# A weighted one-hot made by VectorE alone, and lone dots moved between the blocks of a scatter

**Profiler page.** The page is one execution under the profiler, slowest core; times in us unless marked ns, Lnnn a source line. Parts: engine busy times, 40 slices in busy tenths (PEclk is TensorE's granted clock), DMA queues, the critical chain, the costliest instruction groups (busy, mean ns, idle before and its releaser), DMA issues. The chain is left out here.

```text
span 2327.5 us, 30806 instructions
## 1 busy us (share of the span) xinstructions
PE 2151.2 (92%) x11999; PEld 1919.5 (82%) x11999; DVE 1369.3 (59%) x2887; ACT 431.8 (19%) x1209; POOL 900.0 (39%) x810
## 2 busy tenths in 40 slices
PE   7899999769999999998989999999696998999994
PEld 5559999769999999994545546999595998999994
DVE  2537487769995555543123323757776998554546
ACT  1501211026640000000102210121113662000000
POOL 2001554567774334310021000154457776333332
PEclk9899999889999999998989999999898999999997
DMA  6230888678889999974442133098777888999995
GB/s 208 103 135 12 316 319 326 267 280 260 264 265 402 408 409 409 409 300 144 149 151 75 53 131 141 1 355 330 272 292 256 288 282 300 409 409 409 408 409 212
DMA packets 180384, 615.03 MB, mean 264 GB/s; under 512 B 19860, under 2 KB 21908, under 8 KB 179984
## 3 DMA queue, kind: packets, MB, share of 16 engines
q1 hardware_dynamic: 101392, 327.75, 37.5%
q0 software_dynamic: 78848, 285.31, 33.1%
HBM read 608.77 MB, written 4.22 MB: 263 GB/s over the span
## 5 line engine op out<-in xcount | busy, mean ns | idle before, releaser
L849 PE MATMUL bank<-x_transposed,expert_rows 128*128 128x208 f32 (+1 forms) x4096 | 711.7, 334 | 0.0
L878 PE MATMUL bank<-act,expert_rows 128*128 128x208 f32 (+1 forms) x4096 | 698.0, 334 | 11.7 <-DVE act L1551 11.4
L878 PEld LDWEIGHTS bank<-act,expert_rows 128*128 128x128 f32 x4096 | 697.1, 191 | 12.4 <-DVE act L1551 11.7
L849 PEld LDWEIGHTS bank<-x_transposed,expert_rows 128*128 128x128 f32 x4096 | 693.2, 191 | 0.3 <-issue 0.2
L1503 DVE SCALAR_TENSOR_TENSOR x_nat<-gathered_rows,gather_w,x_nat 128x1024 f32<-128x1024 f32 x256 | 328.8, 1284 | 298.9 <-DMA gathered_rows<-peer_v,gather_idx 298.0
L1495 DVE CUSTOM_DVE_ANT_0 gathered_rows<-gathered_rows,x_nat 128x1024 f32<-128x1024 f32 x256 | 329.7, 1297 | 194.8 <-DMA gathered_rows<-peer_u,gather_idx 194.3
L647 POOL DMA_INDIRECT gathered_rows<-peer_v,gather_idx x256 | 242.8, 948 | 392.4 <-DVE x_nat L1503 370.4
L647 POOL DMA_INDIRECT gathered_rows<-peer_u,gather_idx x256 | 266.6, 1041 | 227.9 <-DVE u_dot_x L1495 129.0
L632 POOL TENSOR_TENSOR hit<-hit,top_idx_f 128x1024 f32<-128x1024 f32 (+2 forms) x24 | 58.4, 2432 | 446.5 <-DVE hit L1468 446.5
L653 POOL TENSOR_TENSOR hot_a<-hot_a,slots_t 128x512 f32<-128x512 f32 x100 | 175.4, 1756 | 57.9 <-DVE hot_a L1541 57.8
L820 PE MATMUL bank<-x_transposed,peer_w_q 128*128 128x128 f32 (+2 forms) x1024 | 148.0, 305 | 3.7 <-ACT x_transposed L1025 3.7
(11 more groups left out here) (246 smaller groups left out, 1647.4 us busy)
## 6 DMA issues: line engine op xcount, KB each, us to landing
expert_rows<-peer_u_t SPq DMA_DIRECT2D x256, 512.0 KB, 5.1
expert_rows<-peer_v SPq DMA_DIRECT2D x256, 512.0 KB, 8.1
peer_w_q<-peer_w_q SPq DMA_DIRECT2D x8, 2048.0 KB, 18.0
fox_w_in<-fox_w_in SPq DMA_DIRECT2D x6, 2048.0 KB, 7.9
rg_w_in<-rg_w_in SPq DMA_DIRECT2D x4, 2048.0 KB, 17.3
rg_w_out<-rg_w_out SPq DMA_DIRECT2D x1, 4096.0 KB, 12.7
gathered_rows<-peer_u,gather_idx POOLq DMA_INDIRECT x256, 6.9
gathered_rows<-peer_v,gather_idx POOLq DMA_INDIRECT x256, 11.2
```

What stands on the lines that cost most here:

```text
L849: last = pe.matmul(ps(name, 128, 0, TDS[layer]), lhsT=EXP[slot][:, c * 128:c * 128 + 128], rhs=XT[:, c, N0:N0 + TDS[layer]], start=c == 0, ...
L878: last = pe.matmul(ps(name, 128, 0, TDS[layer]), lhsT=EXP[slot][:, c * 128:c * 128 + 128], rhs=ACTS[:, b, 0:TDS[layer]], start=b == 0, sto ...
```

**Timings so far.**

| what | before |
|---|---|
| time, median of 3 runs | 2334.38 us (2332.81 to 2340.89) |
| span of the profiled execution (the only time recorded for it) | 2327.5 us |
| TensorE busy | 2151.2 us (92%) |
| VectorE busy | 1369.3 us (59%) |
| GpSimd busy | 900.0 us (39%) |
| `hot_a` comparison, VectorE L1541 | 100 times, mean 769 ns |
| `hot_a` weighting, GpSimd L653 | 100 times, mean 1756 ns |
| `dot`, VectorE L1495 | 256 times, mean 1297 ns |
| layer 1: end of the fifth of the 16 lone dots (L1495) | 1760.4 us |
| layer 1: end of the copies of the transposed slots (ScalarE L1098, L1099) | 1764.1 us |
| 1820 to 1860 us, in the scatter of layer 1 | TensorE 40.00, VectorE 40.00, GpSimd 31.74 us busy |

**Computes.**

```python
def chunk(xb):
    q = (xb @ w_q).reshape(PEER_CHUNK, PEER_HEADS, D_KEY)
    s1 = jnp.einsum('thc,hkc->thk', q[..., :D_HALF], keys1)
    s2 = jnp.einsum('thc,hkc->thk', q[..., D_HALF:], keys2)
    v1, i1 = lax.top_k(s1, PEER_TOPK)
    v2, i2 = lax.top_k(s2, PEER_TOPK)
    cand = (v1[..., :, None] + v2[..., None, :]).reshape(PEER_CHUNK, PEER_HEADS, 256)
    cand_idx = (i1[..., :, None] * N_KEYS + i2[..., None, :]).reshape(PEER_CHUNK, PEER_HEADS, 256)
    sc, j = lax.top_k(cand, PEER_TOPK)
    idx = jnp.take_along_axis(cand_idx, j, axis=-1)
    g = jax.nn.softmax(sc, axis=-1)
    act = jax.nn.gelu(jnp.einsum('thkd,td->thk', u[idx], xb))
    return jnp.einsum('thk,thkd->td', g * act, v[idx])
```

**Modification.** The product of comparison and gate weight is made by VectorE in one instruction for each token (four for a group) with two scalar operands, in place of one comparison for a group on VectorE and one multiplication in place on GpSimd; GpSimd's part of it and its semaphore are gone, and GpSimd's instruction stream in this stage holds gathers alone. The lone dots ahead of the scatter go from 16 to 5; in every fourth block of the scatter two dots stand instead of one, so that 55 instead of 44 are done between its blocks. The last 12 stay behind it.

```diff
-LONE_DOTS = 16
+LONE_DOTS = 5
...
+def dots_at(b):
+    return 2 if (b - SCATTER_FROM) % 4 == 1 else 1
...
-        def weigh_hot(layer, n):
-            g.wait_ge(eq_ready, GROUPS_TO[layer] + n + 1)
-            hot = AHOT[:, n % HOTS, :, :]
-            g.tensor_tensor(hot, hot, SLT[:, 2, n * GRP:(n + 1) * GRP].unsqueeze(2).to_broadcast([128, GRP, NK]), ALU.mult).then_inc(hot_a_ready, 1)
-
...
             for n in range(done, done + LONE_DOTS):
                 gather(layer, n)
             done += LONE_DOTS
-            for i in (1, 2):
-                moved(g, ("sl", layer, i))
-            for n in range(HOTS):
-                weigh_hot(layer, n)
-            for b in range(SCATTER_FROM, NK):
-                for n in groups_at(layer, b):
-                    if n + HOTS < GROUPS[layer]:
-                        weigh_hot(layer, n + HOTS)
-                gather(layer, done)
-                done += 1
             for n in range(done, 2 * SLOTS):
                 gather(layer, n)
...
-        def make_eq(layer, n):
+        def hot_a(layer, n):
             if n >= HOTS:
                 computed(v, ("g", layer, n - HOTS))
-            hot = AHOT[:, n % HOTS, :, :]
-            v.tensor_tensor(hot, IOTA128[:, :].unsqueeze(1).to_broadcast([128, GRP, NK]),
-                            SLT[:, 0, n * GRP:(n + 1) * GRP].unsqueeze(2).to_broadcast([128, GRP, NK]), ALU.is_equal).then_inc(eq_ready, 1)
+            for q in range(GRP):
+                t = n * GRP + q
+                ins = v.tensor_scalar(AHOT[:, n % HOTS, q, :], IOTA128[:, :], SLT[:, 0, t:t + 1], SLT[:, 2, t:t + 1], ALU.is_equal, ALU.mult)
+            ins.then_inc(hot_a_ready, 1)
...
             for n in range(HOTS):
-                make_eq(layer, n)
+                hot_a(layer, n)
             for b in range(SCATTER_FROM, NK):
                 if b > SCATTER_FROM:
                     weigh_block(layer, b)
                 for n in groups_at(layer, b):
                     apply(layer, n)
                     if n + HOTS < GROUPS[layer]:
-                        make_eq(layer, n + HOTS)
-                dot(layer, sent)
-                sent += 1
+                        hot_a(layer, n + HOTS)
+                for _ in range(dots_at(b)):
+                    dot(layer, sent)
+                    sent += 1
             return sent
```

More of the change, by code:

```diff
@@ L79, in weighed @@
     return len([s for s in range(GROUPS[layer]) if SCATTER_AT[layer][s] < b])
-DOTS_LEFT = SLOTS - 4 * DOTS_A_PICK - LONE_DOTS - BETWEEN
+def dots_at(b):
+    return 2 if (b - SCATTER_FROM) % 4 == 1 else 1
 QCOL = [NS, TT, 2 * TT]
@@ L392, in trunk @@
     act_weighed = sem("act_weighed")
-    eq_ready, hot_a_ready, hot_b_ready = sem("eq_ready"), sem("hot_a_ready"), sem("hot_b_ready")
+    hot_a_ready, hot_b_ready = sem("hot_a_ready"), sem("hot_b_ready")
     idx_ready, rows_used, dots_gelu = sem("idx_ready"), sem("rows_used"), sem("dots_gelu")
```

**After the run.** Faster: a run takes 1.7% less time than it did.

The changed kernel takes 2297.79 us (median of 4 runs, 2291.42 to 2300.98) against 2334.16 us for the kernel before: the ratio is 0.9831, with a 95% interval of 0.9809 to 0.9853. That is 36.4 us by the medians, inside the forecast range, at less than the 45 us of the sum.

A forecast was written before the change was run, and what follows sets the result against it. The prediction took TensorE to set the pace around the change; 40.1 us from both stalls plus 5 us of late waits, VectorE level and the V part unchanged, made about 45 us: 2289 us, between 2274 and 2312.

The forecast's parts named there:

- the 45 us of the sum: Whole kernel: total predicted saving of about 45 us, giving 2289 us.
- Both stalls go, 40.1 us: TensorE's stalls ahead of the first scatter group, 18.3 us in layer 0 and 21.8 in layer 1, both vanish.
- 1.12 was forecast: Scatter: about 50 groups a layer at 1.12 instead of 0.77 us on VectorE, adding 18 us.
- run the U blocks without a gap until the first group: Both expert parts: TensorE sets the pace and works the U blocks without waiting until the first scatter group.
- VectorE's short multiplications: Scatter: VectorE's multiplication of only 8 columns falls from 0.87 us to 0.2 to 0.3 us without GpSimd.
- The gain of about 34 us a layer: Scatter: shorter 8-column multiplications, 43 times, give VectorE about 34 us back.
- VectorE stays level in the scatter: Scatter: 14 us for eleven dots and 18 us for one-hots are offset by about 34 us back.
- 5 us of the late waits come back: V part's waits for VectorE's last product, 4.2 and 7.2 us: 5 us of them counted as gain.
- The V part loses nothing: V part: no loss, since as many rows remain to be gathered behind the scatter.
- TensorE sets the pace: Around the change, in both layers' expert parts, TensorE is the limiting engine.
- The strongest way to the other side: Scatter: short multiplications don't shrink, VectorE needs 32 us more each and becomes the limit; about 2348 us; slower overall 0.04.

**Why the forecast held in direction and range, and where its sum was too large.**

The main cause of the measured gain: TensorE no longer stands still ahead of the first scatter group, 18.3 us in layer 0 and 21.8 us in layer 1, because VectorE makes the first one-hots after five lone dots instead of sixteen; and VectorE can take the other eleven dots into the scatter without holding TensorE up at the one-hots there, because GpSimd no longer works beside it. The change took 36.4 us off (2334.16 to 2297.79 us, ratio 0.9831, 0.9809 to 0.9853). With the order of the dots changed alone the ratio was 0.9946, and TensorE waited thirteen times for one-hots inside the scatter, 21.3 us in all; with the one-hot moved to VectorE alone it was 0.9918, and the stalls stayed at 36.7 us. With the whole change, and a multiplication that nobody uses put back on GpSimd for each group, it waited 34 times for one-hots, 40.5 us in all. In the profiled executions, 29.5 us apart, TensorE waited 41.0 us less for one-hots, 3.3 us more at the start of the V parts, 3.4 us more at the end of layer 1, and 5.3 us more ahead of block 56 of the U parts, where both kernels run the same instructions; that makes 29.0 us.

- *Both stalls go, 40.1 us.* Right. In the changed kernel TensorE has no wait for a one-hot at all, and the one-hots of a group take 1.08 us where 1.12 was forecast. The forecast left out that a stall also lowered the clock: just behind it the granted clock was 0.50, and the first group's sixteen products took 3.48 us in layer 0 and 3.79 us in layer 1, against 1.95 us in the changed kernel. That is 3.4 us more given back at this place; over the whole run TensorE's busy time fell by 1.2 us (2151.2 to 2150.0). Nor did TensorE run the U blocks without a gap until the first group, as the forecast says: it waited 14.2 and 27.5 us ahead of block 56 before the change, and 16.6 and 30.3 us after it.
- *VectorE's short multiplications (`weigh_block`, L1560 before) shrink once GpSimd is gone, to 0.2 to 0.3 us.* Right, and shown: 997 ns mean before, 282 after, and 835 with a multiplication that nobody uses put back on GpSimd, which made the kernel 63 us slower than the changed one. The Trainium skill's page "SBUF — State Buffer", section "Who interferes with whom", says that a VectorE instruction with two operands in SBUF contends with a GpSimd instruction that reads SBUF, as an exclusive lock, so that the later one fully blocks. The traces agree: the 8 columns took 0.99 us and ended with GpSimd's instruction, where they take 0.16 alone, and a product with one operand in PSUM, inside which GpSimd's instruction started, was not held (0.75 us, and 1.04 for GpSimd's). The gain of about 34 us a layer that the forecast sets down for it was too large: 43 times the difference between its 0.87 us and 0.2 to 0.3 us makes 25 to 29 us, and measured it was 30.8 us (85.7 to 24.2 us in both layers together).
- *VectorE stays level in the scatter, and 5 us of the late waits come back.* This step missed. The first half was about right: from the first group to the first V product VectorE was busy for 172.6 and 165.2 us before, and for 169.2 and 160.9 us after, nearly all of the time in both. For the second half the forecast gives no reason: where VectorE is as full as before, TensorE still has to wait for it at the start of the V part. The waits went from 4.2 and 7.2 to 5.1 and 9.6 us, 3.3 us more instead of 5 us less, a miss of 8.3 us and the largest part of the distance between the forecast 45 and the measured 36 us. That the eleven dots do it is shown: with those dots left behind the scatter, the late waits were 2.8 us in all.
- *The V part loses nothing, and TensorE sets the pace.* The first is nearly right: the V part's length on TensorE stayed (361.6 and 363.0 us in layer 0, 336.0 and 335.8 in layer 1, from first to last product). The second holds for layer 0 alone. The end of layer 1 is set by the gathered rows: TensorE reached its V part 32.7 us earlier, and the last weighted row started 29.4 us earlier; TensorE's wait for it grew from 16.2 to 19.6 us. So what TensorE gains in layer 1 is passed on only as far as the rows follow. They follow the stall's end, because VectorE's last dots stand in and behind the scatter, which starts sooner: the last dot of layer 1 came 450.6 us behind the start of the U part, against 464.8 before. With the eleven dots behind the scatter TensorE began the V part of layer 1 at 1906.8 instead of 1923.9 us, and the kernel was no faster (ratio 0.9860, 0.9841 to 0.9880). Whether the late wait of layer 1 by itself costs anything was not tried, since that run moved the dots too.
- *The strongest way to the other side*, short multiplications that don't shrink and about 2348 us, did not come. The run that forced it, with GpSimd kept busy, took 2360.88 us: right in kind, and still too small.

What stays open is how much of the 36 us belongs to layer 1's end alone; the runs spread by 9.6 us, and no run changed one layer only.

**What to carry to other kernels.**

When an engine that paces a stage waits once for a long time, look at the program order of the engine it waits for: work that nobody needs yet may stand ahead of the first thing that is needed. Before moving such work into a stage, see whether the engine has room there, and whether its short instructions are long because another engine holds them up; a record that ends with another engine's record is the sign. And follow the gain to the end of the next stage: a wait behind the change may be the slack of a chain that ends later.

**What the runs showed of the hardware.**

The hold works both ways: GpSimd's 128x512 multiplication took 1.04 us beside no dot (VectorE's 128x1024 multiplication and sum, with both operands in SBUF) and 1.96 us when it started inside one, and a dot that started under it took 2.05 instead of 1.2 us. A hundred such multiplications on GpSimd, with a result that nobody uses, made the kernel 63 us slower.

Four scalar operations on 128x128 with two scalars a row (353 ns each by the median record) took 1.08 us in a row, against 769 ns mean for the one comparison of 128x512 that they replaced. VectorE spends more on the one-hots, and the stage is still no longer: with this alone changed, and GpSimd's part gone, TensorE went from the first group to the first V product in 171.1 and 159.0 us, against 173.4 and 165.7 before.
